# Scatter of the expert results as one f32 product from two alternating row buffers

**Profiler page.** The page is one execution under the profiler, slowest core; times in us unless marked ns, Lnnn a source line. Parts: engine busy times, 40 slices in busy tenths (PEclk is TensorE's granted clock), DMA queues, the critical chain, the costliest instruction groups (busy, mean ns, idle before and its releaser), DMA issues.

```text
span 528.9 us, 8650 instructions
## 1 busy us (share of the span) xinstructions
PE 437.7 (83%) x3443; PEld 306.3 (58%) x3443; DVE 237.5 (45%) x611; ACT 164.7 (31%) x314; POOL 110.1 (21%) x100
## 2 busy tenths in 40 slices
PE   1749999999999978699999899999594865568683
PEld 0329999887889655689997655554241231313221
DVE  1350280437647665857556745555432131323023
ACT  4044434562755356343436121121110000100013
POOL 3008998443352003600520000000000000000000
PEclk9879999999999999599997899999887788879897
DMA  7989965525648787904799399999999999998982
GB/s 284 412 228 347 326 201 160 175 88 191 265 156 322 254 321 259 362 1 160 317 398 378 141 348 372 372 391 419 420 423 423 420 424 421 424 421 333 426 321 84
DMA packets 53791, 161.14 MB, mean 305 GB/s; under 512 B 5769, under 2 KB 31474, under 8 KB 41714
## 3 DMA queue, kind: packets, MB, share of 16 engines
q1 hardware_dynamic: 53040, 159.44, 79.1%
q10 hardware_dynamic: 642, 1.08, 0.6%
q0 software_dynamic: 64, 0.02, 0.0%
HBM read 159.47 MB, written 1.05 MB: 304 GB/s over the span
## 4 chain that ended last, share of the span: by engine, by line
PE 60%; DMA 21%; DVE 8%; SPq 4%; ACT 3%; issue 2%; ACTq 0%; DVEq 0%
PE bank L1751 22%; PE bank L2124 14%; DMA ring<-in_w_expert_up_dram 6%; PE bank L2012 4%; DMA ring<-in_w_ada_dram 4%; DMA fifth<-in_w_expert_up_dram 4%; DMA extra<-in_w_expert_up_dram 4%; DMA ring<-in_w_expert_down_dram 3%; PE bank L2141 3%; PE bank L1722 2%; PE bank L2090 2%; DVE probs L1297 1%; PE bank L1851 1%; SPq L630 1%; PE bank L2171 1%
## 5 line engine op out<-in xcount | busy, mean ns | idle before, releaser
L524 POOL TENSOR_TENSOR ring_lo<-ring,whi 128x512 fp32r<-128x512 f32 x76 | 101.1, 1365 | 156.2 <-ACT whi L795 156.1
L2124 PE MATMUL bank<-ring,xgT 128*32 128x512 f32 (+2 forms) x352 | 80.9, 652 | 24.2 <-DMA ring<-in_w_expert_up_dram 10.7
L2124 PEld LDWEIGHTS bank<-ring,xgT 128*32 128x32 f32 (+1 forms) x352 | 26.0, 130 | 77.7 <-issue 75.5
L2124 PE MATMUL bank<-extra,xgT 128*32 128x512 f32 (+2 forms) x112 | 51.4, 622 | 0.0
L2141 PE MATMUL bank<-ring,aT 128*32 128x512 f32 (+1 forms) x88 | 34.9, 666 | 18.5 <-DMA more<-in_w_expert_down_dram 17.5
L795 ACT ACTIVATE whi<-ring 128x2048 fp32r<-128x2048 f32 (+1 forms) x25 | 46.3, 1861 | 5.7 <-DMA ring<-in_w_in_dram 5.5
L1751 PE MATMUL bank<-whi,hThi 128*128 128x256 f32 (+1 forms) x144 | 41.8, 290 | 5.5 <-DVE ring_lo L1172 5.5
L1628 DVE SCALAR_TENSOR_TENSOR thg<-thg,bank 128x256 f32<-128x256 f32 x10 | 4.2, 421 | 88.7 <-ACT thg L1016 88.7
L1751 PE MATMUL bank<-ring_lo,hThi 128*128 128x256 f32 (+1 forms) x144 | 41.6, 289 | 0.0
L1751 PE MATMUL bank<-whi,hTlo 128*128 128x256 f32 (+1 forms) x144 | 41.6, 289 | 0.0
L2124 PE MATMUL bank<-fifth,xgT 128*32 128x512 f32 (+1 forms) x80 | 40.6, 666 | 0.0
(11 more groups left out here) (364 smaller groups left out, 1024.5 us busy)
## 6 DMA issues: line engine op xcount, KB each, us to landing
ring<-in_w_ada_dram SPq DMA_DIRECT2D x24, 1024.0 KB, 9.0
ring<-in_w_expert_gate_dram SPq DMA_DIRECT2D x21, 1024.0 KB, 10.7
ring<-in_w_expert_up_dram SPq DMA_DIRECT2D x21, 1024.0 KB, 12.4
ring<-in_w_in_dram SPq DMA_DIRECT2D x16, 1024.0 KB, 9.2
more<-in_w_expert_down_dram SPq DMA_DIRECT2D x14, 1024.0 KB, 15.8
ring<-in_w_expert_down_dram SPq DMA_DIRECT2D x9, 1024.0 KB, 15.8
extra<-in_w_expert_down_dram SPq DMA_DIRECT2D x7, 1024.0 KB, 13.1
extra<-in_w_expert_gate_dram SPq DMA_DIRECT2D x6, 1024.0 KB, 9.8
```

Of the source, the lines that this page charges most:

```text
L524: ins = eng.tensor_tensor(lo[:, w], chunk(kind, n)[:, w], hi[:, w].bitcast(F32), ALU.subtract)
L2124: ins = pe.matmul(bank[2 + pb][rows_of, part.start * FF:part.stop * FF], xgT[d % 2][:, k, pb * P + j * width:pb * P + (j + 1) * width], pa ...
```

**Timings so far.**

- median of 3 executions: 532.33 us (529.88 to 533.48)
- profiled execution, its own time: 530.62 us
- its span in the profile: 528.9 us
- TensorE products (PE): 437.7 us busy, 83%
- VectorE (DVE): 237.5 us, 45%
- ScalarE (ACT): 164.7 us, 31%
- GpSimd (POOL): 110.1 us, 21%
- DMA: 161.14 MB, mean 305 GB/s
- mean granted TensorE clock: 0.921

**Reference program.**

```python
comb = jnp.sum(jax.nn.one_hot(eidx, N_EXPERTS) * wts[..., None], axis=1)   # two experts a token
out = jnp.zeros_like(hf)
for e in range(N_EXPERTS):
    ye = (jax.nn.silu(hf @ w_expert_gate[e]) * (hf @ w_expert_up[e])) @ w_expert_down[e]
    out = out + comb[:, e:e + 1] * ye
x = x + gt2 * out
```

**Modification.** The rounded copy, the subtraction and the tiles `yhi` and `ylo` go. The weighted rows stay in f32, in two buffers that the units use in turn, and the scatter is one f32 product for each of its four outputs, with `putT` read as f32. The scatter waits for the weighted rows instead of the low half.

```diff
-    yhi = e("yhi", [P, D], F32R)
-    y_at = e.at
-    ylo = e("ylo", [P, D], F32R)
-    y = place("y", [P, D], F32, y_at)
-    y_last = place("y_last", [P, D], F32, yhi_at)
+    ys = [e(f"y{n}", [P, D]) for n in range(2)]
...
-                        if u < TAIL:
-                            for n in range(2):
-                                s = slice(n * 512, n * 512 + 512)
-                                act.wait_ge(y_ready, 2 * done + n + 1)
-                                act.activation(yhi[:, s], y[:, s], ACT.Copy).then_inc(yhi_ready, 1)
...
                         if u < TAIL:
-                            weighted(u, y)
-                            for n in range(2):
-                                s = slice(n * 512, n * 512 + 512)
-                                dve.wait_ge(yhi_ready, 2 * (r * TAIL + u) + n + 1)
-                                dve.tensor_tensor(ylo[:, s], y[:, s], yhi[:, s].bitcast(F32), ALU.subtract).then_inc(ylo_ready, 1)
+                            weighted(u, ys[1 - u % 2])
...
-                    weighted(TAIL, y)
-                    weighted(TAIL + 1, y_last)
+                    weighted(TAIL, ys[1])
+                    weighted(TAIL + 1, ys[0])
...
-                def scatter(s, b, m, first=False):
+                def scatter(u, r, b, m, first=False):
+
+                    s = r * TAIL + u
 
                     for half in range(2):
                         n = 2 * m + half
                         if m == 0:
-                            pe.wait_ge(ylo_ready, 2 * s + half + 1)
+                            pe.wait_ge(y_ready, 2 * (r * UNITS_IN + u) + half + 1)
                         if not (first and n < 2):
                             pe.wait_ge(sc_drained, 4 * s - 1 + n)
-                        for q, y in enumerate((yhi, ylo)):
-                            ins = pe.matmul(bank[6 + n % 2][:, :], putT[b][:, m * P:(m + 1) * P],
-                                            y[:, half * 512:half * 512 + 512], start=(q == 0), stop=(q == 1))
-                        ins.then_inc(sc_done, 1)
+                        pe.matmul(bank[6 + n % 2][:, :], putT[b][:, m * P:(m + 1) * P].bitcast(F32),
+                                  ys[1 - u % 2][:, half * 512:half * 512 + 512], start=True, stop=True).then_inc(sc_done, 1)
```

More of the change, by code:

```diff
@@ L445, in layer_kernel @@
         down_done = sem("down_done")
-        yhi_ready = sem("yhi_ready")
-        ylo_ready = sem("ylo_ready")
         sc_done = sem("sc_done")
@@ L2205, in rounds @@
                         if 0 < u <= TAIL:
-                            scatter(r * TAIL + u - 1, 1 - pb, 0, first=(u == 1 and not late))
+                            scatter(u - 1, r, 1 - pb, 0, first=(u == 1 and not late))
                         if d + 1 < BLOCKS:
@@ L2209, in rounds @@
                         if 0 < u <= TAIL:
-                            scatter(r * TAIL + u - 1, 1 - pb, 1)
+                            scatter(u - 1, r, 1 - pb, 1)
                         pe.wait_ge(a_ready, done_before + 1)
@@ L2225, in rounds @@
                     down(TAIL, r)
-                    add_finals(TAIL, y, r)
+                    add_finals(TAIL, ys[1], r)
                     pe.wait_ge(aT_ready, (r + 1) * UNITS_IN)
                     down(TAIL + 1, r)
-                    add_finals(TAIL + 1, y_last, r)
+                    add_finals(TAIL + 1, ys[0], r)
                     if not late:
```

**Forecast.** The prediction took TensorE to bound the expert stage up to about 370 us, then the weights' arrival. Of 4.5 us of delay, 3 to 3.5 us reach the transfers: 532.3 + 3.4 = 535.7 us, range 532.0 to 538.8.

**Effect.** Change in run time: +0.53%.

| | before | after |
|---|---|---|
| median | 531.55 us (526.99 to 534.96, 19 runs) | 534.52 us (531.88 to 537.54, 19 runs) |
| ratio to before | | 1.0053, 95% interval 1.0036 to 1.0070 |
| profiled execution, its own time / its span | 530.62 / 528.9 us | 533.82 / 532.1 us |
| TensorE, VectorE, ScalarE busy | 437.7, 237.5, 164.7 us | 447.5, 229.4, 154.6 us |
| mean granted TensorE clock | 0.921 | 0.925 |

The changed kernel is 2.97 us slower by the medians. VectorE and ScalarE have 8 and 10 us less to do, TensorE 10 us more.

A forecast was written before the change was run, and what follows sets the result against it.

The forecast's parts named there:

- Two limits in turn: Expert stage: TensorE's products limit up to about 370 us; the weights' arrival limits from 380 us on, at 422 GB/s.
- The price of one scatter: TensorE, each unit's scatter: four f32 products take 3.65 us against 2.16, about 1.5 us more, 12 us over eight units.
- Three units count, five don't: Scatters of units 1, 2 and 3 delay later gate and up by 1.5, 3.0, 4.5 us; later ones fall into weight waits.
- A backlog in the queue: Weight loads at the 12.39 us wait: some 2 us of backlog absorbs part of the last delay, leaving 3 to 3.5 us.
- the push: Delay of the end of gate and up in units 2, 3 and 4 by longer scatters: 1.5, 3.0 and 4.5 us.
- second stretch late in the stage: Last loads wait for TensorE, adding 1.5 us or more; with all 4.5 us arriving, about 539 us; clearly slower: chance 0.22.
- Copies and subtractions bring nothing: ScalarE and VectorE: removing sixteen copies and sixteen subtractions, two a unit, gains nothing, as neither stands in the chain.

**Why the prediction was right.**

The main cause of the slowdown is TensorE's longer scatter in three units, those of units 0 to 2, which TensorE works on during units 1 to 3 (the prediction calls them by these numbers). Four f32 products stand where eight float32r ones stood, and each scatter took 3.54 us in place of 2.16. With the f32 products in these three units alone the kernel was 3.9 us slower than before (ratio 1.0075, 1.0052 to 1.0098), with them in the other five alone it was not (1.0002, 0.9982 to 1.0023). The whole change measured +2.97 us (1.0053, 1.0036 to 1.0070); +3.4 us was forecast.

- **Two limits in turn, TensorE up to about 370 us and the weights' arrival behind.** Held. Before 370 us the chain of waits is TensorE's products without a gap. From the gate and up products of unit 1 to the end of the long wait behind those of unit 4 the transfers ran at 393 GB/s before and at 375 after; from 380 to 450 us they ran at 422 in both. The 374 and 375 GB/s that the prediction read are two single slices of 10 us. The Trainium skill, Perfetto Trace Analysis, "Optimization Strategy", says that the most-contended engine may change over the time of a kernel; this trace agrees, with TensorE busy for all of the 10 us from 330 on and for 46 of the 70 us from 380 on.
- **The price of one scatter, 3.65 us in place of 2.16.** Measured 3.54: 1.38 us more, not 1.5. The forecast took the price from another place, the eight records of the last unit's f32 products; the same eight records were 0.11 us shorter in the scatter. The Trainium skill, FP8 and Floating Point Precision, "TensorE Precision Notes", states that true FP32 takes four passes through the array. The trace is near that: one f32 product of 512 columns took 0.86 us at a granted clock of 1.00, 3.7 times the 0.23 us from the start of one float32r product to that of the next. It shows the f32 product as two records; a pair of float32r products took 0.46 to 0.56 us.
- **Three units count, five don't.** Held. The time from the gate and up products of one unit to those of the next, for units 1 to 3, went from 15.47 to 16.84 us, 4.1 us in all where 4.5 was forecast. With sixteen extra f32 products put into the scatters of units 4 to 7 the time came out at 1.0111 (1.0063 to 1.0158) of before, too wide to judge by, but TensorE's waits for the down weights there shrank from 15.3 to 2.6 us, and the span from unit 4 on kept its 168 us.
- **A backlog in the queue takes up part, and 3 to 3.5 us of the push arrive at the transfers.** Held in size. Measured against 422 GB/s, the stretch of 67.82 us at 393 GB/s left 4.7 us of transfer time unused before, and that of 70.68 us at 375 GB/s left 7.9 us: 3.2 us more, where TensorE's products took 4.1 us more. It was 7.9 us too with the f32 products in the three units alone, and 4.9 us with them in the other five. With another 10.3 us of products added to the three units it was 18.2 us, 10.3 us more, so about 1 us is taken up once and nothing of what comes on top; there the whole time was 12.3 us (9.9 to 13.8) above before. That the 1 us is the backlog fits this, but no run changed the backlog alone. The length of the long wait tells nothing by itself: 12.39 us before and 11.16 after, but 13.05 us in a kernel that is the same up to there, whose transfers brought in some 0.7 MB more by its end.
- **No second stretch late in the stage.** The forecast named one, worth 1.5 us or more, as its way to a clearly slower kernel. Between 480 and 490 us the transfers did run at 279 GB/s after and 320 before, but the longer scatters of the five late units alone cost at most 1.2 us by the interval, with a median difference of 0.3.
- **Copies and subtractions bring nothing.** Held. Without them and with eight float32r products (the high half counted twice, the low one left out) the kernel took 532.56 us against 532.33 (1.0008, 0.9982 to 1.0033). Sixteen copies of 0.63 us and sixteen subtractions of 0.69 us stood in nobody's way. The two row buffers aren't needed for the effect either: the kernels with the f32 product in some units had one.

**What to carry to other kernels.**

Trading side work on idle engines for a dearer instruction on TensorE cost here what TensorE pays in those units where it is the limit, less about 1 us that the transfers took up, and nothing that could be measured elsewhere. Split the stage by what limits it, count the units in each part, and multiply only there. A stream of weight loads tells the two parts apart: where it runs below its best rate (393 against 422 GB/s here, over the whole stretch) and its issuer waits for products, the products are on the path. The time it leaves unused against its best rate is a steadier measure of what reaches the end than the length of a single wait: it was 4.7 to 4.9 us in three kernels whose three scatters were as before and 7.9 to 8.1 us in three with the longer ones. Here the pair is the better choice for the scatters of units 0 to 2; for the others either form gave the same time.

**What was not expected.**

The scatter before was nearly as much bound by VectorE, which reads its results, as by its products. Leaving one product of two out in three units took about 1 us off TensorE in each, yet the time from one unit to the next shortened from 15.47 to only 15.23 us. VectorE's additions out of the two banks, 0.68 us each, came next: they stand behind VectorE's other work for the unit, started 0.5 us after the first two products were done, and held TensorE up. The f32 products of 0.86 us, in contrast, leave VectorE waiting: its waits for the scatter went from 1.8 to 9.4 us. So cheaper products alone gained little there (531.20 us against 532.33, ratio 0.9982, 0.9959 to 1.0006), while dearer ones cost TensorE their full price.
